# Low part of the first task's rows ahead of the sorted places: a new order on VectorE

## The diff under test

The low part of the first task's rows is made right behind the task table. The rank sum, the two place columns and their release follow it, then the gates and VectorE's own reading of the task count. No operation is added, dropped or resized, and the other engines' programs are as they were.

```diff
             offs = RT[:, 408:416]
             before(offs, cnt, 420)
-            done(V.tensor_tensor(rank, rank, offs.unsqueeze(1).to_broadcast([P, 5, NE]), ALU.add))
-            for k, a_ in enumerate((a1, a2)):
-                done(V.tensor_tensor(tmp, a_, rank, ALU.mult))
-                done(V.tensor_reduce(r1, tmp, AX.X, ALU.add))
-                ins = V.tensor_copy(SLOT[:, :].rearrange("p (t k) -> p t k", k=2)[:, :, k], r1)
-                (done(ins, slot_ready) if k else done(ins))
...
             done(V.tensor_copy(TASK[:, :], num), task_ready)
+            def x_split_low(t):
+                dve.wait_ge(x_high, t + 1)
+                V.tensor_tensor(x_parts[1].rearrange("p (a k) n -> p a (k n)", a=2), PS[:, 0:2, :],
+                                x_parts[0].rearrange("p (a k) n -> p a (k n)", a=2).bitcast(F32), ALU.subtract).then_inc(xT_ready, 1)
+
+            x_split_low(0)
+            done(V.tensor_tensor(rank, rank, offs.unsqueeze(1).to_broadcast([P, 5, NE]), ALU.add))
+            for k, a_ in enumerate((a1, a2)):
+                done(V.tensor_tensor(tmp, a_, rank, ALU.mult))
+                done(V.tensor_reduce(r1, tmp, AX.X, ALU.add))
+                ins = V.tensor_copy(SLOT[:, :].rearrange("p (t k) -> p t k", k=2)[:, :, k], r1)
+                (done(ins, slot_ready) if k else done(ins))
 
             dve.wait_ge(gate_exp, 1)
             done(V.tensor_scalar(g2, ex, 1.0, ALPHA, ALU.add, ALU.mult))
             done(V.reciprocal(g1, g2))
             done(V.tensor_tensor(g2, g1, ex, ALU.mult))
             T = dve.value_load(TASK[0:1, 2 * NT:2 * NT + 1], min_val=1, max_val=NT)
 
-            def x_split_low(t):
-                dve.wait_ge(x_high, t + 1)
-                V.tensor_tensor(x_parts[1].rearrange("p (a k) n -> p a (k n)", a=2), PS[:, 0:2, :],
-                                x_parts[0].rearrange("p (a k) n -> p a (k n)", a=2).bitcast(F32), ALU.subtract).then_inc(xT_ready, 1)
-
-            x_split_low(0)
             with dve.Fori(0, T) as t:
```

## The program it belongs to

```python
def moe_ffn(h, w_r, b_r, w_gu, w_dn):
    logits = jnp.einsum('btd,de->bte', h, w_r).astype(jnp.float32) + b_r.astype(jnp.float32)
    top_v, top_i = lax.top_k(logits, TOP_K)            # TOP_K = 2
    gate = jax.nn.softmax(top_v, axis=-1)
    comb = jnp.einsum('btk,btke->bte', gate, jax.nn.one_hot(top_i, N_EXPERTS, dtype=jnp.float32)).astype(h.dtype)
    out = jnp.zeros_like(h)
    for e in range(N_EXPERTS):                         # N_EXPERTS = 8
        out = out + comb[..., e:e + 1] * swiglu(h, w_gu[e], w_dn[e])
    return out
```

## Baseline

| what | us |
|---|---|
| median of 3 runs | 1858.37 (1857.05 to 1860.88) |
| the profiled execution: its own time / its span | 1859.55 / 1858.0 |
| TensorE busy over the span | 1706.1 (92%) |
| VectorE / ScalarE / GpSimd busy | 1371.0 (74%) / 959.5 (52%) / 52.3 (3%) |
| the seven operations for the sorted places, on VectorE | from 1215.27 to 1216.81 |
| the task table is written as integers | starts 1222.93, takes 0.17 |
| the first scatter / the first matmul of the first task start | 1217.68 / 1226.68 |

### Profiler output for the unedited kernel

How to read it: one execution, slowest core, us unless ns; L and a number is a source line. 1 busy time by engine, 2 the same in 40 slices (tenths; PEclk the granted TensorE clock), 3 DMA queues, 4 the chain that set the end, 5 groups by cost and what they waited for, 6 DMA issues and landing times.

```text
span 1858.0 us, 28401 instructions
## 1 busy us (share of the span) xinstructions
PE 1706.1 (92%) x10473; PEld 1462.3 (79%) x10473; DVE 1371.0 (74%) x2177; ACT 959.5 (52%) x1293; POOL 52.3 (3%) x74
## 2 busy tenths in 40 slices
PE   4998888999999999969998889989999999999990
PEld 4997455989999999969984558878888888888880
DVE  7798667477556555577986674678888889888886
ACT  4336665253121222223346663357878888888882
POOL 0000000000000000000000000020000000000002
PEclk8999887999999999989998887989999999999995
DMA  3741011112222232116411111479999999999974
GB/s 157 207 144 33 23 69 46 57 56 96 79 90 80 72 99 80 46 46 164 124 75 46 69 46 41 181 280 361 376 375 380 377 380 379 380 376 377 377 302 164
DMA packets 73446, 330.37 MB, mean 178 GB/s; under 512 B 16131, under 2 KB 29123, under 8 KB 55619
## 3 DMA queue, kind: packets, MB, share of 16 engines
q1 hardware_dynamic: 64674, 301.60, 44.1%
q0 software_dynamic: 6800, 23.38, 3.8%
q10 hardware_dynamic: 1872, 4.06, 0.6%
HBM read 310.23 MB, written 22.85 MB: 179 GB/s over the span
## 4 chain that ended last, share of the span: by engine, by line
PE 77%; DVE 15%; ACT 3%; issue 3%; DMA 1%; POOL 1%; ACTq 0%; DVEq 0%; POOLq 0%; SPq 0%
PE ps L2014 19%; PE ps L1668 18%; PE ps L1925 14%; PE ps L2035 10%; DVE x L1129 4%; PE ps L1813 2%; PE ps L1833 2%; PE ps L1783 1%; ACT parena L842 1%; DVE w_middle L1065 1%; PE ps L1904 1%; PE ps L2020 1%; PE ps L1795 1%; PE ps L1634 1%; DVE x L1275 1%
## 5 line engine op out<-in xcount | busy, mean ns | idle before, releaser
L831 ACT ACTIVATE w_high<-w 128x1024 fp32r<-128x1024 f32 x82 | 87.0, 1061 | 346.1 <-PE ps L1925 169.0
L2014 PE MATMUL ps<-h_high,hidden_low 128*128 128x512 f32 x576 | 191.1, 403 | 8.0 <-DVE hidden_low L1541 5.2
L2014 PE MATMUL ps<-mixed_high,hidden_low 128*128 128x512 f32 (+1 forms) x576 | 161.2, 358 | 0.0
L665 ACT ACTIVATE h_high<-w 128x2048 fp32r<-128x2048 f32 x74 | 139.1, 1912 | 10.8 <-DMA w<-in_moe_gu 8.5
L1925 PE MATMUL ps<-h_low,w_high 128*128 128x288 f32 (+1 forms) x656 | 141.6, 297 | 0.0
L2014 PEld LDWEIGHTS ps<-h_high,hidden_low 128*128 128x128 f32 x576 | 110.1, 191 | 34.8 <-issue 5.4
L1668 PE MATMUL ps<-hidden_low,w_high 128*128 128x288 f32 x608 | 131.2, 297 | 0.0
L1129 DVE SCALAR_TENSOR_TENSOR x<-uext,par,x 128x512 f32<-128x512 f32 x240 | 124.4, 518 | 8.5
L665 ACT ACTIVATE mixed_high<-w 128x2048 fp32r<-128x2048 f32 (+1 forms) x72 | 113.5, 1624 | 26.5 <-DMA w<-in_moe_gu 25.9
L842 ACT ACTIVATE parena<-ps 128x512 f32<-128x512 f32 (+4 forms) x136 | 69.9, 514 | 108.1 <-PE ps L1813 34.7
L1925 PE MATMUL ps<-h_high,w_low 128*128 128x288 f32 (+1 forms) x574 | 123.7, 297 | 0.0
(11 more groups left out here) (393 smaller groups left out, 3997.8 us busy)
## 6 DMA issues: line engine op xcount, KB each, us to landing
w<-in_moe_gu SPq DMA_DIRECT2D x61, 2048.0 KB, 7.8
carena<-in_moe_dn SPq DMA_DIRECT2D x48, 1024.0 KB, 7.2
w<-in_split_w SPq DMA_DIRECT2D x82, 512.0 KB, 3.5
w<-in_w_in SPq DMA_DIRECT2D x32, 512.0 KB, 4.2
bias<-in_moe_dn SPq DMA_DIRECT2D x12, 1024.0 KB, 8.7
w<-in_moe_gu_last SPq DMA_DIRECT2D x12, 1024.0 KB, 7.8
parena<-sorted_rows POOLq DMA_DIRECT2D x12, 512.0 KB, 7.0
bias<-in_moe_dn SPq DMA_DIRECT2D x12, 512.0 KB, 10.6
```

The costliest lines, as they stand in the source:

```text
L665: nc.scalar.activation(up_high[c % 2][:, half], up_raw[k_ % 3][:, half], ACT.Copy).then_inc(up_high_ready, 1)
L831: done(nc.scalar.activation(piece_parts[p % 4][0], piece_raw[p % 4], ACT.Copy), w_high)
L2014: last = M(PS[:, 2 + c % 2, 0:n], x_[:, k, :], w[:, k, :], start=(k == j == 0), stop=(k == KD - 1 and j == 2))
```

## Expected

TensorE was taken to bound the kernel, without a gap in a steady stretch, so a first-task pause moves the end almost one for one. Net +8.7 us plus 0.8 us added gave 1868 us, range 1864 to 1872.

## Measured

Run time went up by 1.2%.

The changed kernel takes 1881.10 us (median of 4 runs, 1879.27 to 1882.91) against 1858.78 us for the kernel before on the same chip: a ratio of 1.0117, 95% interval 1.0102 to 1.0132. That is about 22 us slower; 9.6 us were forecast. The profiled execution took 1880.14 us, with a span of 1878.6 us.

A forecast was written before the change was run, and what follows sets the result against it.

The forecast's parts named there:

- the gain at the front: Start of the first task: earlier low rows let the first product start 2.7 us earlier, only waited away at ScalarE's wait.
- the places come 8.7 us late and that ScalarE's wait hands this on: First task: scatter starts 8.7 us later, ScalarE's copy behind GpSimd's release goes to about 1244.5; net +8.7 us.
- the term for the scatter meeting the weight loads: Scatter beside the first task's weight loads: up to 2 us more; 0.8 us added for this, quieter queues and clock together.
- The way to the other side that the forecast named: Scatter, no longer sharing queues, makes up its delay; weight stream paces the steady stretch; 2.7 us come through: 1855.7 us.
- products at a lower clock behind a longer pause: First task's products: 24 took 7.42 us behind the old pause, 5.62 later; a longer pause can cost clock, unsized alone.

## Looking back

### Why the prediction had the direction right and the size wrong

**Main cause of the outcome.** The sorted places became ready 8.6 us later against the rest of the program, so the scatter of the token rows started that much later and ran beside the first task's weight loads; its last part then took 14.33 us to land instead of 4.18. In the first task ScalarE waits for a buffer that GpSimd releases only behind the landing, and the rest of the task waits for ScalarE, so TensorE stood still for 23.2 us. Keeping the weight loads away from the scatter, in the otherwise unchanged new order, brought the landing to 4.49 us and the kernel's loss from 22.3 us to 9.1 (1870.19 against 1861.09).

**That the gain at the front would be lost: right.** The first product starts 2.6 us earlier against the end of the high rows (ScalarE's rounded copy of the first task's rows), about as forecast (2.7), and nothing of it reaches the end. With the low rows' half of the change alone the kernel took 1864.43 us against 1861.09. The forecast said that this gain would only be waited away; by the trace of that half it also did harm, because an earlier first product asks for the weight loads earlier, and beside them the scatter's landing took 9.57 us instead of 4.18.

**That the places come 8.7 us late and that ScalarE's wait hands this on: right, but the wait is not the only carrier.** The shift is 8.6 us. With the weight loads held back the kernel was 9.1 us slower than before (1870.19 against 1861.09), which is near this shift. With GpSimd's release put ahead of the scatter, so that ScalarE does not wait for it, the changed kernel took 1865.35 us and the kernel before, with the same move, 1855.20: the change then costs 10.2 us instead of 22.3. What remains comes at least in part by a way that the forecast did not have: the last landing then took 21.10 us, the second task's rows are read from the scattered ones, and TensorE waited 6.5 us for them.

**The step that failed: the term for the scatter meeting the weight loads, sized as "up to 2 us more" without a working.** The landing took 10.2 us more (14.33 - 4.18), and 9.8 us of that are the loads' (14.33 against 4.49 with them held back). Another 0.9 us lies in the issuing of the ten scatters that the rows go in (13.1 us from the first to the last before, 14.0 after), which the loads did not cause: it was 14.0 without them too. The measured parts are 8.6 + 0.9 + 10.2 = 19.7 us until GpSimd's release and 0.7 us for the products behind the longer pause (8.12 us instead of 7.42); this part of the program also arrived 0.8 us later in that profile. Of these 21.2 us the spans show 20.6. The size was in reach: the scatter moves 4.72 MB, the loads asked for while it runs another 4.72 MB, and the steady stretch moves about 380 GB/s, at which the two take 25 us together. Started at 1227, they could not both be done much before 1252; the forecast had the release at 1244.5. It took the 17 us from the first scatter's issue to the last landing as a fixed delay to be shifted, and not as bytes that need a free stretch of the queues; the change had moved them out of one (95% busy with the scatter before, 30% after) into one that the weights needed.

The Trainium skill says, in "DMA: Bandwidth & Descriptors", section "Issuing engines are not separate DMA queues", that transfers started by ScalarE, SyncE or GpSimd run on the same 16 DMA engines and interleave. By that rule the scatter's queue of its own does not protect it, and the traces agree: with 0, 2.10 and 4.72 MB of SyncE's loads beside it, the last scatter landed in 4.49, 8.77 and 14.33 us.

**The way to the other side that the forecast named did not come.** It held that the scatter might make up its delay on quieter queues. They were quieter at first (49% busy from 1225 to 1235 us; 95% where the scatter ran before) and then full (393 GB/s from 1235 to 1245 us). But quiet queues do not speed the scatter up: with the weight loads held back it still took 18.5 us from its first issue to its last landing, 14.0 of them GpSimd's issuing, against 17.3 in the kernel before.

**The clock: small behind the pause.** The forecast allowed for products at a lower clock behind a longer pause. The granted clock of the changed kernel is 0.61 of the 2.4 GHz level on average from 1245 to 1275 us, behind and in the pause, and the first 24 products took 8.12 us instead of 7.42; the same number later takes 5.62 in both kernels. That is 0.7 us of the 22. Ahead of the pause, where the forecast did not look, the clock drew the loads forward: from 1225 to 1235 us it was 0.72 of that level on average in the profile of before and 1.00 in that of the changed kernel, the first block's 24 products took 7.5 and 5.7 us, and the first weight load was asked for 4.4 us earlier against the end of the high rows, not 2.6. It is not so in every execution: in the profile of the changed kernel with the loads held back, the clock was 0.68 of that level from 1225 to 1230 us, against 1.00 in the same window of the changed kernel itself.

**What stays open.** It is not shown why the changed kernel is a few us slower than the kernel in which only the places are late (1881.10 and 1877.12 us, in different comparisons). Its loads are asked for about 6 us earlier against the scatter's start, but the two landings (14.33 and 15.63 us) do not rank them so. In the two profiles, counted from the end of the high rows, ScalarE's copy to the released buffer starts 32.9 and 31.4 us later, which accounts for 1.5 us; the rest was not tried further.

### What to carry to other kernels

An operation of 1.5 us that looks like a side job may be what starts a transfer: before moving it, add up the bytes that this transfer will meet in its new place, at the rate that the profile shows, and compare with the slack of everyone who waits for it. Starting the main chain earlier also starts its loads earlier, and these can push back a transfer on which the same chain waits. Look for waits that hold more than they need: here the release of a buffer stood behind a scatter with which it had nothing to do, and moving it brought 0.3% on the kernel before; with the release moved, the low rows early and the places left in front the kernel took 1853.01 us against 1860.00.

### What the runs showed of the hardware that had not been expected

GpSimd's issuing of a scatter is slow when it begins while VectorE makes the low part of a weight block, an operation that reads two tiles in SBUF. The changed kernel's timeline (VectorE's two operations in one row):

```profile
1227.99 4.49 DVE L1031 TENSOR_TENSOR w_low<-w,mixed_high 128x2048 fp32r<-128x2048 f32 x2 [1.14 <-ACT mixed_high L665]
...
1228.42 2.73 POOL L612 DMA_INDIRECT sorted_rows<-qarena,slot  x1 [0.30 <-issue]
...
1231.45 1.86 POOL L612 DMA_INDIRECT sorted_rows<-qarena,slot  x1 [0.30 <-issue]
...
1233.62 0.95 POOL L612 DMA_INDIRECT sorted_rows<-qarena,slot  x1 [0.30 <-issue]
```

The two issues that begin within VectorE's 4.49 us take 2.73 and 1.86 us, the others 0.90 to 1.02 us. In the changed kernel with GpSimd's release put ahead of the scatter, where VectorE runs on, seven of the ten issues were slow (1.86 to 2.94 us), and first to last took 20.1 us instead of 14.0. Each of the seven began within such an operation, the other three did not. The weight loads on the queues are not the cause: with them held back the same two issues of the changed kernel took 2.73 and 1.86 us. The Trainium skill states in "GPSIMD Engine Reference", section "1. Specifications", that GpSimd's way to SBUF is shared with VectorE, with contention from VectorE operations with two SBUF inputs; these rows agree, though no run here took VectorE's operation away to show it alone.

Where the ten scatters were issued alike, the last landing grew almost in proportion to the bytes asked for beside it, by 2.0 to 2.1 us per MB, whether one load or three were added. It is no fixed price: where the issuing took 20.0 us instead of 14.0, the same single load had landed before the last scatter was issued, and that landed in 4.18 us.
